# Where the probabilities of heads 0 to 3 get their division: ahead of the transpose, or in it

## The chip, the cores and the metric

The kernel runs on one core of one Trainium2 chip. Its time is the device time of one execution in microseconds (us); the number for a kernel is the median over its runs. The engines are TensorE (PE; its weight loads are listed as PEld), VectorE (DVE), ScalarE (ACT), GpSimd (POOL) and SyncE (SP, which here only issues transfers).

## The reference, cut to what matters

The reference is a two-layer encoder trunk over 256 tokens of 1024 channels in float32. Layer 0 mixes tokens with 8 heads of neighbourhood attention and 8 groups of Fourier mixing; layer 1 with a bidirectional mLSTM. Behind each stands a mixture of 32 experts. The change touches the attention of layer 0 alone, of which this is the core:

```python
s = jnp.einsum('brjqhd,brajchd->bhrjqac', qg, kg).astype(jnp.float32) * (dh ** -0.5) + bias[None]
s = jnp.where(col_valid[:, :, None, :], s, -jnp.inf)
p = jax.nn.softmax(s.reshape(*s.shape[:-2], kr * NA_KCB), axis=-1).reshape(s.shape)
o = jnp.einsum('bhrjqac,brajchd->brjqhd', p.astype(v.dtype), vg)
```

The softmax divides each row of exponentials by its sum, and the result is multiplied with V.

## The kernel before, in words

The weights of the experts (64 experts in two layers, three matrices of 2 MB each) pass through 11 slots of on-chip memory. SP issues their transfers in one fixed order and waits ahead of each until its slot is free; some of the slots are used during attention for other things. Layer 0's eighth piece (n = 7, L497) waits for all eight row maxima, piece 8 for the copy of the last attention output (`s_o`, L1315), pieces 9 and 10 for the out-projection, piece 11 for half of the first gate matrix (L506).

Attention takes 256 queries in two tiles (`qt`, or t) of 128 rows, against 256 keys. The steps of head h, each on an engine with an order written out by hand:

- TensorE: `scores` for two heads at once.
- DVE, `row_max(h)`: adds the bias while it moves the scores from PSUM into `P_a[h % 4]`, then takes the row maxima. Four such buffers exist, so heads 4 to 7 wait until the turn (`s_pT`) of the head four earlier is done.
- ScalarE, `exp_scores(h)`: two exponentials of 128x256, each with its row sums (L806).
- DVE, `inv_sum(h)`: reciprocals of the sums, `s_rl` (L1311).
- POOL, L656: two multiplications that scale the rows of both tiles in place, `s_pn`.
- TensorE, `probs_T(h)` (L1940): four transposes of 128x128 into a PSUM bank.
- ScalarE, `copy_probsT(h)` (L820): a copy of the bank to on-chip memory, with the queries' order turned round.
- TensorE, `times_v(hp)`: the product with V for two heads, then DVE's copy (L1315).

Between these, TensorE also does the Fourier mixing (`seq_dft`, `channel_dft`; their copies are L813 on ScalarE, L1321 on DVE) and the rows of the out-projection that need Fourier outputs alone. Its order runs scores(2), probs_T(0), two channel transforms, probs_T(1), scores(3), two channel transforms, probs_T(2), probs_T(3), times_v(0), and on. ScalarE's order before is exp(1), the last L813 copy, exp(2), copy_probsT(0), exp(3), copy_probsT(1), exp(4), copy_probsT(2), exp(5), copy_probsT(3), and on. Products of TensorE (`mm`, L1562; `product`, L1857; `turned`, L2014) are in float32. Line L736 is a copy with a scale per row that ScalarE does in the expert stage, L760 an activation without one.

Of the kernel before, what the change touches and what calls it, by code (L numbers as in the profile page):

```python
# [19 lines left out]
P = 128  # L20
# [3 lines left out]
ACT = mybir.ActivationFunctionType  # L24
# [4 lines left out]
T = 256  # L29
TT = T // P  # L30
DC = D // P
# [3 lines left out]
HEADS = 8  # L35
HP = HEADS // 2
# [106 lines left out]
def build(nc, a, out):  # L143
    ctx = ExitStack()
    with ctx:
# [3 lines left out]
        def sem(name):  # L149
            return ctx.enter_context(nc.semaphore(name))  # L150
# [19 lines left out]
        def carve(at, sizes):  # L170
            views, o = {}, 0
            for name, n in sizes:
                views[name] = at[:, o:o + n]
                o += n
            assert o <= at.shape[1], o
            return views

        area = mem[:, SLOTS * SLOT:SLOTS * SLOT + AREA]
# [13 lines left out]
        ident = cst[:, C_IDENT:C_TRI]  # L192
# [14 lines left out]
        def mbank(b):  # L207

            return psum[:, (b + 4) % 8, :]
# [95 lines left out]
        s_ex = sem("exp_done")  # L305
        s_rl = sem("inv_sum_ready")
        s_pn = sem("probs_normed")
        s_pT = sem("probsT_in_psum")
        s_pTc = sem("probsT_copied")
        s_pv = sem("pv_done")  # L310
# [4 lines left out]
        def moe_sems(l):  # L315
# [42 lines left out]

        half_k = DC // 2 * 512
        TS = {"T3": slot(6)[:, 0:half_k], "T2": slot(6)[:, half_k:2 * half_k]}  # L360
        A = {**carve(area, [("mixT", DC * T), ("PT0", TT * T), ("PT1", TT * T), ("PT2", TT * T), ("st", 160)]),
             **carve(slot(4), [("xnT", DC * T), ("sq", TT * D)]),
             **carve(slot(5), [("qkT", 8 * T), ("AB", 4 * 2 * T)]),
             **carve(slot(8), [("qk", TT * 1024), ("vf", TT * 1024)]),
# [29 lines left out]
        P_a = A["qk"].rearrange("p (b t k) -> p b t k", b=4, t=TT)  # L394
# [218 lines left out]
        @block.gpsimd  # L613
        def _(pool):
            def bcast(row, n):
                return row.rearrange("(o n) -> o n", o=1).broadcast_to([P, n])

            pool.wait_ge(s_load["x"], 16)
            pool.wait_ge(s_load["x_low"], 16)
            for t in range(TT):  # L620
                pool.tensor_copy(x3[:, t].rearrange("p (c q) -> p c q", c=DC),
                                 x_in[:, t].rearrange("p (q c) -> p c q", c=DC)).then_inc(s_xd, 1)
            pool.wait_ge(*arrived["A", 3])
            for r in range(2):
                for k in range(BIAS_ROWS):


                    base = (k + 5 - r) * REL_C + (REL_C // 2 - (GRID_W - 1))
                    src = bass.AP(tensor=a["ev_rel_bias"].tensor, offset=base,
                                  ap=[[1, GRID_W], [REL_SIZE, HEADS], [1, GRID_W]])  # L630
                    pool.dma_start(bias_a[GRID_W * r:GRID_W * (r + 1), k], src).then_inc(s_load["bias"], 16)

            pool.wait_ge(s_load["bias"], 16 * 2 * BIAS_ROWS)
            pool.wait_ge(s_load["lc0"], 16)
            every = A["bias"].rearrange("p (n k) -> p n k", k=GRID_W)
            pool.tensor_tensor(every, every, namask.unsqueeze(1).broadcast_to([P, BIAS_ROWS * HEADS, GRID_W]),
                               ALU.add).then_inc(s_biasm, 1)
            route = w_route[:, 0:2 * DC * ROUTE].rearrange("p (l c n) -> p l c n", l=2, c=DC)
            pool.memset(w_route[:, 2 * DC * ROUTE:], 0.0).then_inc(s_rw, 1)
            for l in range(2):  # L640
                pool.dma_start(route[:, l, :, 0:GROUPS],
                               a["moe_w_rg"][l].rearrange("(p c) n -> p c n", p=P)).then_inc(s_load["route"], 16)
                pool.dma_start(route[:, l, :, GROUPS:ROUTE],
                               a["moe_w_re"][l].rearrange("(p c) n -> p c n", p=P)).then_inc(s_load["route"], 16)
                pool.dma_start(b_route[:, l * ROUTE:l * ROUTE + GROUPS],
                               bcast(a["moe_b_rg"][l], GROUPS)).then_inc(s_load["route"], 16)
                pool.dma_start(b_route[:, l * ROUTE + GROUPS:(l + 1) * ROUTE],
                               bcast(a["moe_b_re"][l], EXPERTS)).then_inc(s_load["route"], 16)
            pool.dma_start(w_gates[:, :].rearrange("p (c n) -> p c n", c=DC),
                           a["od_w_in"][0, :, 3072:3104].rearrange("(p c) n -> p c n", p=P)).then_inc(s_load["gates"], 16)  # L650
            pool.dma_start(b_gates[:, :], bcast(a["od_gate_bias"][0], 32)).then_inc(s_load["gates"], 16)

            for h in range(HEADS):
                pool.wait_ge(s_rl, h + 1)
                for t in range(TT):
                    pool.tensor_scalar(P_a[:, h % 4, t], P_a[:, h % 4, t],  # L656
                                       A["st"][:, 64 + 2 * h + t:65 + 2 * h + t], None, ALU.mult).then_inc(s_pn, 1)

            pool.wait_ge(s_load["route"], 128)
            pool.wait_ge(s_load["gmoe"], 32)  # L660
            each = w_route[:, 0:2 * DC * ROUTE].rearrange("p (k n) -> p k n", n=ROUTE)
            pool.tensor_tensor(each, each, g_dealt[:, 0:2 * DC].unsqueeze(2).broadcast_to([P, 2 * DC, ROUTE]),
                               ALU.mult).then_inc(s_rw, 1)

            pool.wait_ge(used["B"], PIECES)
            pool.dma_start(C["lcst"], a["c_layer1"]).then_inc(s_load["lc1"], 16)  # L666
            pool.wait_ge(s_pp, 17)
            pool.wait_ge(s_ts, 11)
            pool.tensor_tensor(w_g1[:, lo], w_g1[:, hi], w_g1[:, lo], ALU.subtract).then_inc(s_cg, 1)
            pool.wait_ge(*arrived["C", 5])  # L670
            pool.wait_ge(s_pp, 18)
            pool.tensor_tensor(TC3, w_v1[:, hi], w_v1[:, lo], ALU.subtract).then_inc(s_cg, 1)
            pool.wait_ge(*arrived["C", 4])
            pool.wait_ge(s_cg, 2)
            pool.tensor_tensor(w_v1[:, lo], TC3, w_v0[:, lo], ALU.add).then_inc(s_cg, 1)
            pool.wait_ge(s_pp, 22)
            pool.wait_ge(s_ts, 12)
            pool.tensor_tensor(w_v1[:, lo], w_v1[:, hi], w_v1[:, lo], ALU.subtract).then_inc(s_cg, 1)
# [3 lines left out]
        def _(act):  # L682
# [99 lines left out]
            for b in range(2):  # L782
                act.wait_ge(used["A"], b + 1)
                nc.scalar.activation(u_block(0, b), mbank(2 * b), ACT.Copy,
                                     scale=inv_rms(0)).then_inc(s_ua["A"], 1)
# [17 lines left out]
            def exp_scores(h):  # L803
                act.wait_ge(s_mx, h + 1)
                for t in range(TT):
                    nc.scalar.activation(P_a[:, h % 4, t], P_a[:, h % 4, t], ACT.Exp,  # L806
                                         bias=A["st"][:, 80 + 2 * h + t:81 + 2 * h + t],
                                         accum_out=A["st"][:, 100 + 2 * h + t:101 + 2 * h + t]).then_inc(s_ex, 1)

            def copy_f1(c):  # L810

                act.wait_ge(s_f1, c + 1)
                nc.scalar.copy(AB[:, c, 0:2 * HALF], mbank(6 + c % 2)[:, 0:2 * HALF]).then_inc(s_f1c, 1)  # L813

            def copy_probsT(h):

                act.wait_ge(s_pT, h + 1)
                if h >= 4:
                    act.wait_ge(s_pv, h // 2 - 1)
                nc.scalar.copy(PT_a(h).rearrange("p (g j) -> p g j", j=GRID_W)[:, :, ::-1],  # L820
                               mbank(4 + h % 2).rearrange("p (g j) -> p g j", j=GRID_W)).then_inc(s_pTc, 1)

            copy_f1(0)
            copy_f1(1)
            exp_scores(0)
            copy_f1(2)
            exp_scores(1)
            copy_f1(3)
            exp_scores(2)
            copy_probsT(0)  # L830
            exp_scores(3)
            copy_probsT(1)
            exp_scores(4)
            copy_probsT(2)
            exp_scores(5)
            copy_probsT(3)
            exp_scores(6)
# [722 lines left out]
        def _(pe):  # L1560
            def mm(out_, lhsT, rhs, start=True, stop=True):
                return nc.tensor.matmul(out_, lhsT, rhs, start=start, stop=stop)  # L1562
# [369 lines left out]

            def probs_T(h):

                pe.wait_ge(s_pn, 2 * (h + 1))
                if h >= 2:
                    pe.wait_ge(s_pTc, h - 1)
                for kt in range(TT):
                    for qt in range(TT):
                        last = nc.tensor.transpose(mbank(4 + h % 2)[:, kt * T + qt * P:kt * T + (qt + 1) * P],  # L1940
                                                   P_a[:, h % 4, qt, kt * P:(kt + 1) * P], ident)
                last.then_inc(s_pT, 1)

            def out_rows(nb, t, chunks):
# [74 lines left out]
            for half, w_half, x_half in ((0, w_q[:, lo], xc_lo[0]), (1, w_q[:, hi], xc_hi[0])):  # L2019
                for c in range(DC // 2):  # L2020
                    pe.wait_ge(s_xTv, COPIES_BEFORE[2] + half * 4 + c + 1)
                    last = turned(half, w_half, x_half, True, (c,))
# [212 lines left out]
```

## Time and profile before

| | us |
|---|---|
| median of 3 runs (lowest to highest) | 1136.79 (1136.23 to 1137.77) |
| the profiled execution | 1133.44 |
| its span, first to last instruction | 1131.2 |
| TensorE busy, share of the span | 844.7, 75% |
| DVE busy | 284.6, 25% |
| ScalarE busy | 167.4, 15% |
| POOL busy | 60.7, 5% |
| HBM read over the span | 436.91 MB, 387 GB/s |

The shares are averages over stages with different limits. Attention lies between about 62 and 107 us of the span. Views that go with time (stretches, timelines) have to be read for that window; a line such as L1562 is a helper through which most products pass, so it has to be told apart by the shape of the tile and by its time. Matmul spans overlap, since they are pipelined, and a group's time in a timeline runs from the start of its first instruction to the end of its last.

### The profile page before, as it was taken

Reading aid. Unit: us, or ns where it says so; the run is one execution under the profiler, and the core shown is the slowest. Engines: PE = TensorE matmul, PEld = TensorE weight load, DVE = VectorE, ACT = ScalarE, POOL = GpSimd, SP = SyncE. Lnnn points to the kernel's source line nnn. Section 1 sums busy time; section 2 is a strip of 40 time slices with the busy share of each in tenths; the row PEclk is TensorE's granted clock in tenths of the full one; section 3 lists DMA queues with packets and bytes.
Section 4 is the critical chain, followed back from the end, with each engine's and each line's share of the span. In section 5 each row is a group of like instructions: output and inputs, shape, how many; then the busy total and the mean of one; then the engine's idle time right before and its main releaser. Section 6 shows DMA issues by size and latency. Waiting matters only on the chain.

```text
span 1131.2 us, 20636 instructions
## 1 busy us (share of the span) xinstructions
PE 844.7 (75%) x9249; PEld 506.3 (45%) x9249; DVE 284.6 (25%) x845; ACT 167.4 (15%) x459; POOL 60.7 (5%) x52
## 2 busy tenths in 40 slices
PE   9999996666576757666799999966666775665566
PEld 4454663334344434333684555634343442433343
DVE  3752521011012111010478645211110020111111
ACT  2141210001011000100313232101010010101011
POOL 1561000000000000000005000000000000000000
PEclk9999997888888887888999999989887696889888
DMA  9996799999999999999990697999999999999997
GB/s 341 329 351 260 319 428 427 426 428 426 427 427 426 427 428 425 426 428 427 395 368 15 260 375 283 426 428 426 427 427 426 427 427 427 426 427 427 426 428 286
DMA packets 46871, 439.29 MB, mean 388 GB/s; under 512 B 4736, under 2 KB 5984, under 8 KB 21952
## 3 DMA queue, kind: packets, MB, share of 16 engines
q1 hardware_dynamic: 44240, 433.96, 92.4%
q0 software_dynamic: 1088, 2.97, 1.3%
q8 instruction: 73, 1.20, 0.4%
q10 hardware_dynamic: 1456, 1.04, 0.3%
q14 instruction: 14, 0.11, 0.0%
HBM read 436.91 MB, written 1.05 MB: 387 GB/s over the span
## 4 chain that ended last, share of the span: by engine, by line
DMA 54%; PE 36%; DVE 5%; ACT 1%; SPq 1%; issue 1%; another core or an unknown queue 1%; POOL 0%; DVEq 0%; ACTq 0%
DMA mem<-in_moe_w_up 42%; PE psum L1562 26%; DMA mem<-in_od_w_in 4%; PE psum L1857 4%; DMA mem<-in_moe_w_down 3%; PE psum L1754 2%; DMA mem<-in_ev_w_in 2%; DMA mem<-in_moe_w_gate 2%; PE psum L2014 1%; PE psum L1746 1%; PE psum L1681 0%; PE psum L1583 0%; SPq L515 0%; DVE mem L1118 0%
## 5 line engine op out<-in xcount | busy, mean ns | idle before, releaser
L1562 PE MATMUL psum<-mem 128*32 128x256 f32 (+5 forms) x6856 | 556.6, 429 | 261.5 <-DMA mem<-in_moe_w_up 224.6
L1562 PEld LDWEIGHTS psum<-mem 128*32 128x32 f32 (+3 forms) x6856 | 295.0, 129 | 490.4 <-issue 392.8
L1161 DVE TENSOR_TENSOR mem<-psum,mem 128x128 f32<-128x128 f32 x62 | 18.1, 291 | 639.7 <-ACT mem L760 622.2
L760 ACT ACTIVATE mem<-psum 128x128 f32<-128x128 f32 x62 | 17.2, 277 | 511.3 <-PE psum L1562 511.3
L1754 PE MATMUL psum<-mem 32*128 32x256 f32 x1024 | 73.3, 400 | 3.0 <-ACT mem L766 2.0
L1857 PE MATMUL psum<-mem 128*128 128x512 f32 x168 | 74.6, 596 | 1.0 <-DVE mem L1361 0.7
L1562 PE MATMUL psum<-mem,x 128*128 128x128 f32 (+1 forms) x512 | 64.4, 287 | 7.2 <-DVE mem L1118 3.7
L1562 PEld LDWEIGHTS psum<-mem,x 128*128 128x128 f32 x512 | 62.7, 204 | 8.8 <-DVE mem L1118 4.5
L1754 PEld LDWEIGHTS psum<-mem 32*128 32x128 f32 x1024 | 46.2, 184 | 30.7 <-issue 23.4
L1857 PEld LDWEIGHTS psum<-mem 128*128 128x128 f32 x168 | 31.1, 190 | 40.1 <-issue 38.5
L1126 DVE TENSOR_SCALAR mem<-cst,mem 128x128 f32<-128x128 f32 x124 | 37.2, 342 | 20.7 <-PE psum L1746 20.6
L766 ACT COPY mem<-psum 128x256 f32<-128x256 f32 x62 | 23.1, 372 | 100.6 <-PE psum L1562 100.6
L762 ACT COPY mem<-psum 128x256 f32<-128x256 f32 x62 | 23.1, 372 | 66.3 <-PE psum L1746 66.2
L1746 PE MATMUL psum<-cst,mem 128*128 128x128 f32 x128 | 28.4, 304 | 3.2 <-ACT mem L746 3.2
L736 ACT ACTIVATE mem<-psum,g_dealt 128x128 f32<-128x128 f32 x64 | 18.2, 368 | 60.1 <-PE psum L1562 53.9
L2014 PE MATMUL psum<-mem 128*128 128x128 f32 x224 | 25.8, 276 | 0.1
L1162 DVE STREAM_TRANSPOSE mem<-mem 128x128 f32<-128x128 f32 x62 | 25.1, 405 | 2.1
L2014 PEld LDWEIGHTS psum<-mem 128*128 128x128 f32 x224 | 25.2, 192 | 0.7 <-issue 0.7
L1118 DVE TENSOR_SCALAR mem<-cst,mem,small 128x32 f32<-128x32 f32 x108 | 23.5, 295 | 7.4 <-PE psum L1754 7.4
L666 POOL DMA_DIRECT2D mem<-in_c_layer x1 | 0.6, 598 | 459.3 <-PE psum L1562 459.3
L1746 PEld LDWEIGHTS psum<-cst,mem 128*128 128x128 f32 x128 | 13.2, 143 | 23.8 <-issue 20.1
L1133 DVE TENSOR_SCALAR mem<-psum,g_dealt 128x128 f32<-128x128 f32 x64 | 18.0, 344 | 18.6 <-PE psum L1562 18.1
(223 smaller groups left out, 410.6 us busy)
## 6 DMA issues: line engine op xcount, KB each, us to landing
mem<-in_moe_w_gate SPq DMA_DIRECT2D x64, 2048.0 KB, 47.4
mem<-in_moe_w_up SPq DMA_DIRECT2D x64, 2048.0 KB, 48.1
mem<-in_moe_w_down SPq DMA_DIRECT2D x60, 2048.0 KB, 43.1
mem<-in_od_w_in SPq DMA_DIRECT2D x6, 2048.0 KB, 22.1
mem<-in_ev_w_in SPq DMA_DIRECT2D x3, 2048.0 KB, 18.6
mem<-in_moe_w_down SPq DMA_DIRECT2D x6, 1024.0 KB, 6.7
mem<-in_ev_w_out SPq DMA_DIRECT2D x2, 2048.0 KB, 25.5
mem<-in_od_w_out SPq DMA_DIRECT2D x2, 2048.0 KB, 16.8
```

The source lines that it names most:

```text
L736: nc.scalar.activation(xT_m[:, c], bank(6)[:, c * P:(c + 1) * P], ACT.Copy, scale=g_moe[l][:, c:c + 1]).then_inc(s["xT_a"], 1)
L762: nc.scalar.copy(M["GT"], bank(6)[:, 0:T]).then_inc(s["gtc"], 1)
L766: nc.scalar.copy(M["y"], bank(5)[:, 0:COLS]).then_inc(s["y"], 1)
L1118: ins = V.tensor_scalar(Ss_m[:, t, k], slotid[:, 0:CAP], rk3[:, t, e:e + 1], inv_rms(t), ALU.is_equal, ALU.mult)
L1126: V.tensor_scalar(Gs_m[:, t], slotid[:, 0:CAP].unsqueeze(1).broadcast_to([P, QUAD, CAP]), rk3[:, t, e:e + 1], G3[:, t, e:e + 1], ALU.is_eq ...
L1161: link(V.tensor_tensor(M["h"], src, M["sg"], ALU.mult))
L1162: V.transpose(hT_m, h_m).then_inc(done, 1)
L1562: return nc.tensor.matmul(out_, lhsT, rhs, start=start, stop=stop)
L1746: last = nc.tensor.transpose(bank(6)[:, t * P:(t + 1) * P], M["Gs"][:, t * P:(t + 1) * P], ident)
L1754: last = nc.tensor.matmul(bank(g)[:, t * COLS:(t + 1) * COLS], M["GT"][g * CAP:(g + 1) * CAP, t * P:(t + 1) * P], M["y"][g * CAP:(g + 1) * ...
L1857: last = nc.tensor.matmul(bank(b_), xs[:, c, :], w[:, c, :], start=first and c == 0, stop=True, skip_group_check=True)
L2014: last = nc.tensor.matmul(bank(b_)[:, k * P:(k + 1) * P], w[:, c, k * P:(k + 1) * P], xs[:, c, :], start=first and c == 0 and k == 0, stop ...
```

## The change

For heads 0 to 3 POOL no longer scales the probabilities. ScalarE writes the inverse sums of a head onto a diagonal: `diagonal(h)` copies the identity matrix twice (once per query tile) with the inverse sums as a scale per row. TensorE then turns the unscaled exponentials by a product with this diagonal in place of a transpose with the identity: rows^T times diag gives the turned and scaled tile at once. Heads 4 to 7 stay as they were; their counts on `s_pn` begin at zero. There is one diagonal of 2 x 128 columns, placed behind the small statistics, so `diagonal(h)` waits for the turn of head h - 1.

```diff
+        s_dg = sem("inv_sum_on_diagonal")
...
-        A = {**carve(area, [("mixT", DC * T), ("PT0", TT * T), ("PT1", TT * T), ("PT2", TT * T), ("st", 160)]),
+        A = {**carve(area, [("mixT", DC * T), ("PT0", TT * T), ("PT1", TT * T), ("PT2", TT * T), ("st", 160), ("diag", TT * P)]),
...
-            for h in range(HEADS):
+            for h in range(HP, HEADS):
                 pool.wait_ge(s_rl, h + 1)
...
+            def diagonal(h):
+
+                act.wait_ge(s_rl, h + 1)
+                if h:
+                    act.wait_ge(s_pT, h)
+                for t in range(TT):
+                    nc.scalar.activation(A["diag"][:, t * P:(t + 1) * P], ident, ACT.Copy,
+                                         scale=A["st"][:, 64 + 2 * h + t:65 + 2 * h + t]).then_inc(s_dg, 1)
+
             copy_f1(0)
             copy_f1(1)
             exp_scores(0)
             copy_f1(2)
             exp_scores(1)
+            diagonal(0)
             copy_f1(3)
             exp_scores(2)
             copy_probsT(0)
+            diagonal(1)
             exp_scores(3)
             copy_probsT(1)
+            diagonal(2)
             exp_scores(4)
             copy_probsT(2)
+            diagonal(3)
             exp_scores(5)
             copy_probsT(3)
...
-                pe.wait_ge(s_pn, 2 * (h + 1))
+                if h < HP:
+                    pe.wait_ge(s_dg, 2 * (h + 1))
+                else:
+                    pe.wait_ge(s_pn, 2 * (h - HP + 1))
                 if h >= 2:
                     pe.wait_ge(s_pTc, h - 1)
                 for kt in range(TT):
                     for qt in range(TT):
-                        last = nc.tensor.transpose(mbank(4 + h % 2)[:, kt * T + qt * P:kt * T + (qt + 1) * P],
-                                                   P_a[:, h % 4, qt, kt * P:(kt + 1) * P], ident)
+                        to = mbank(4 + h % 2)[:, kt * T + qt * P:kt * T + (qt + 1) * P]
+                        rows = P_a[:, h % 4, qt, kt * P:(kt + 1) * P]
+                        if h < HP:
+                            last = mm(to, rows, A["diag"][:, qt * P:(qt + 1) * P])
+                        else:
+                            last = nc.tensor.transpose(to, rows, ident)
                 last.then_inc(s_pT, 1)
```

`HP` is 4, `TT` 2, `P` 128.

## Rows read from the trace of the kernel before

**Rows 1.** Stretches: start:end, length, busy of PE PEld DVE ACT POOL, clock, DMA share, GB/s.

```profile
90.00:95.00 5.00, 5.00 (x21) 2.42 (x20) 0.42 (x1) 0.59 (x1) 3.31 (x4) 1.00 1.01 433
95.00:100.00 5.00, 5.00 (x16) 2.37 (x15) 0.00 (x0) 2.07 (x3) 0.00 (x0) 1.00 0.09 33
...
120.00:125.00 5.00, 4.96 (x34) 3.65 (x33) 4.00 (x22) 0.30 (x2) 0.00 (x0) 1.00 0.28 121
...
130.00:160.00 30.00, 28.84 (x483) 18.52 (x478) 7.86 (x28) 5.12 (x16) 0.00 (x0) 1.00 1.01 424
...
400.00:500.00 100.00, 61.58 (x798) 35.27 (x790) 13.12 (x46) 8.29 (x25) 0.00 (x0) 0.81 1.01 427
```

**Rows 2.** Waits of SP's queue over the span: total us, times, longest.

```profile
SPq L497 <- DVE mem L1315: 23.4, 1, 23.4
```

**Rows 3.** Timeline of SP's queue: start, us, queue, line, transfer.

```profile
80.04 0.33 SPq L497 DMA_DIRECT2D mem<-in_moe_w_up  x1
103.75 0.33 SPq L497 DMA_DIRECT2D mem<-in_moe_w_down  x1
...
126.45 0.33 SPq L507 DMA_DIRECT2D mem<-in_moe_w_down  x1
```

**Rows 4.** Chain that ended last, 55 to 220 us: start, us, what.

```profile
75.43 1.83 POOL mem L656 x2
...
82.61 0.44 PE psum L1940 x4
...
157.87 31.77 DMA mem<-in_moe_w_up
```

**Rows 5.** TensorE's timeline, attention: start, us, operation, count, idle before and its releaser.

```profile
70.07 0.66 PE L1940 MATMUL psum<-cst,mem 128*128 128x128 f32 x4 [0.94 <-POOL mem L656]
70.56 1.95 PE L1562 MATMUL psum<-mem 128*128 128x129 f32 x16
72.35 0.60 PE L1940 MATMUL psum<-cst,mem 128*128 128x128 f32 x4
...
75.83 0.60 PE L1940 MATMUL psum<-cst,mem 128*128 128x128 f32 x4
77.31 0.66 PE L1940 MATMUL psum<-cst,mem 128*128 128x128 f32 x4 [0.88 <-POOL mem L656]
77.89 4.71 PE L1562 MATMUL psum<-mem 128*64 128x256 f32 x16
82.44 0.60 PE L1940 MATMUL psum<-cst,mem 128*128 128x128 f32 x4
```

**Rows 6.** POOL's timeline, attention.

```profile
68.18 3.63 POOL L656 TENSOR_SCALAR mem<-mem 128x256 f32<-128x256 f32 x4 [4.99 <-DVE mem L1311]
73.13 1.82 POOL L656 TENSOR_SCALAR mem<-mem 128x256 f32<-128x256 f32 x2 [1.32 <-DVE mem L1311]
...
78.53 1.82 POOL L656 TENSOR_SCALAR mem<-mem 128x256 f32<-128x256 f32 x2 [1.28 <-DVE mem L1311]
```

**Rows 7.** ScalarE's groups by shape, 62 to 157 us: count, busy us, mean ns, idle before.

```profile
L806 ACT ACTIVATE mem<-mem 128x256 f32<-128x256 f32 x16 | 8.0, 502 | 0.4 <-DVE mem L1306 0.3
...
L736 ACT ACTIVATE mem<-psum,g_dealt 128x128 f32<-128x128 f32 x8 | 2.3, 368 | 6.3 <-PE psum L1562 3.2 <-PE psum L1681 3.1
...
L760 ACT ACTIVATE mem<-psum 128x128 f32<-128x128 f32 x4 | 1.1, 277 | 12.3 <-PE psum L1562 12.3
```

**Rows 8.** ScalarE's timeline, first gather of the experts' rows.

```profile
125.42 1.14 ACT L736 ACTIVATE mem<-psum,g_dealt 128x128 f32<-128x128 f32 x4 [3.08 <-PE psum L1681]
```

**Rows 9.** TensorE's timeline, projection of layer 1.

```profile
569.97 14.54 PE L2014 MATMUL psum<-mem 128*128 128x128 f32 x128
```

**Rows 10.** ScalarE's timeline, attention.

```profile
69.03 0.36 ACT L813 COPY mem<-psum 128x258 f32<-128x258 f32 x1
...
76.47 0.58 ACT L820 COPY mem<-psum 128x512 f32<-128x512 f32 x1 [1.91 <-PE psum L1940]
76.95 0.51 ACT L806 ACTIVATE mem<-mem 128x256 f32<-128x256 f32 x1
```

## The prediction

> **What bounds the kernel now.** I read the stretches first. While experts run, from about 130 us on, the DMA engines are never free: 424 to 427 GB/s at a share of 1.01, with TensorE's granted clock at 1.00 in one stretch and 0.81 in another, and TensorE below full in both [rows 1]. There the end is set by when the stream of expert weights starts, not by an engine. Before that it is the other way round. In attention the DMA share is 1.01 until 95 us, then 0.09 at 95 to 100 us and 0.28 at 120 to 125 us [rows 1]: the stream has run out of free slots. The transfers that end these holes wait 23.4 us for the copy of the last attention output, L1315 [rows 2], and are issued at 103.75 us, and at 126.45 us, when half of the first gate matrix has been used [rows 3]. Both stand behind TensorE's order of work. So a microsecond that TensorE's path through attention gains or loses is one of the whole time, as long as the holes are longer than the shift; they are.
>
> Where does that path run in attention? The chain of waits goes over POOL's two multiplications of head 3 (75.43 us plus 1.83), and later joins the stream of weights at 157.87 us [rows 4]. In TensorE's order of time there are two idle spots, 0.94 us ahead of the turn of head 0 (70.07 us) and 0.88 us ahead of that of head 3 (77.31 us), both released by POOL [rows 5]. From the first product with V (77.89 us) on, its rows have no idle until the out-projection, and its clock is 1.00, the level of 2.4 GHz [rows 1, 5]. So the change is worth what it does to the start of that product.
>
> **The change, part by part.**
>
> *POOL's multiplications of heads 0 to 3 go.* These are 8 instructions of 0.91 us; a head's two take 1.82 us [rows 6]. As waits they cost only the two idle spots; heads 1 and 2 hid them.
>
> *ScalarE gets two copies of 128x128 per head, from the on-chip memory, with a scale per row.* Nearest in the trace is L736, a copy of that size with such a scale, out of PSUM: 0.368 us for one [rows 7], and four in 1.14 us [rows 8], so they follow at (1.14 - 0.368) / 3 = 0.257 us. A pair is ready 0.368 + 0.257 = 0.63 us after its start; call this p. Lower bound: L760, without that scale, 0.277 us [rows 7]; with the same overlap of 0.11 us p = 0.277 + 0.167 = 0.44. Upper bound: two exponentials L806, of twice the width, end to end, 2 x 0.502 [rows 7], p = 1.00. I take 0.63, because size and scale are L736's. The function is a copy, as in the DFT copies that stand between exponentials without a table load, so none is added.
>
> *TensorE turns with a product.* A transpose is one instruction; a head's four show as x4 in 0.60 us [rows 5]. A float32 product is two passes, so four become eight. The same shape, 128 rows, 128 columns, new weights each time, is L2014: 128 passes in 14.54 us, 0.114 us each [rows 9]. Four more passes are 4 x 0.114 = 0.454 us per head; call this c. Lower bound: as much again as the four transposes hold in the chain, 0.44 [rows 4]. Upper bound: the channel transform's 16 passes in 1.95 us [rows 5], 4 x 0.122 = 0.49. A cost of nothing is excluded by that row too: it is eight products, and shows 16 passes one after another.
>
> The Trainium skill ("TensorE: Matmul & The Clock Gate", Terms) says that transpose mode makes float32 four times faster, which speaks against turning by a product: by that it would cost four transposes and not two. The rows of L2014 and of the transposes say two. What four would give stands among the rivals.
>
> Now the path in order of time.
>
> Head 0. The inverse sums are there by 68.18 us, when POOL starts on them [rows 6]. ScalarE comes to the new pair where its copy L813 starts now, 69.03 us [rows 10]. Ready at 69.03 + 0.63 = 69.66; TensorE 0.05 later (as behind POOL now, 75.43 + 1.83 to 77.31 [rows 4, 5]): 69.71 us instead of 70.07, 0.36 gained. In general p - 0.99.
>
> Head 1. TensorE comes to it at 72.35 - 0.36 + 0.45 = 72.44 us. Head 0's turn ends at 69.71 + 0.60 + 0.45 = 70.8; ScalarE copies it, takes the second pair 0.48 us later (the distance of the same copy from its successor, 76.47 to 76.95 [rows 10]), and has it ready at about 71.9: not late, by 0.5 us. Queued behind the pair is the exponential of head 3, about 0.5 us later; its inverse sum is only wanted by DVE after the row maxima of head 5, so nobody waits.
>
> Head 2. Turn of head 1 until 72.44 + 0.60 + 0.45 = 73.5, copy 0.48, pair ready at 74.6 (its inverse sums are there by 73.13 [rows 6]); TensorE comes at 75.83 - 0.36 + 0.91 = 76.38 us. Not late, by 1.7 us. Only the passes count.
>
> Head 3. Here the new order bites. The diagonal has one buffer, so this pair waits for head 2's turn, and in ScalarE's order it also stands behind the copy of head 2's probabilities, which waits for the same turn. That ends at 76.38 + 0.60 + 0.45 = 77.43 us (before: 75.83 + 0.60 = 76.43). Then 0.04 until the copy starts (76.43 to 76.47 now), 0.48 until ScalarE takes the next instruction, p = 0.63, and 0.05 to TensorE: 1.20 us of idle TensorE, where 0.88 stood for POOL. Head 3 is turned at 78.63 us instead of 77.31 and takes 0.45 longer: the product with V starts at about 79.66 instead of 77.89.
>
> Sum: (p - 0.99) + 4c + (p + 0.57 - 0.88) = 2p + 4c - 1.30 = 1.26 + 1.82 - 1.30 = **+1.8 us**. With both lower bounds 0.88 + 1.76 - 1.30 = +1.3, with both upper 2.00 + 1.96 - 1.30 = +2.7.
>
> *POOL starts with head 4.* That head's inverse sums come after DVE's row maxima of head 6, which wait for the turn of head 2, 1.0 us later than now. POOL began it at 78.53 and was done at 80.35 us, for a turn at 82.44 [rows 5, 6]; now about 81.4 for 84.2. Nothing.
>
> *DMA.* The transfer issued at 80.04 us [rows 3] waits for the last row maxima and goes some 1.3 us later; the engines are full until 95 us all the same, so that costs nothing. The one at 103.75 and all behind it go 1.8 us later, into holes that are open.
>
> The profiled execution takes 1133.44 us, the span of 1131.2 and 2.2 around it; it becomes 1135.2. The median of the runs is 3.35 us above it, and the same shift on it gives 1136.79 + 1.8 = **1138.6 us**.
>
> **The rivals.**
>
> *The product costs four transposes* (slower beyond doubt). c = 3 x 0.44 = 1.32: 1.26 + 5.28 - 1.30 = +5.2, 1142.0 us. It decides once a pass of this shape takes over 0.145 us: c is then 0.58, and the sum passes 0.2%. Against it: 128 passes of that very shape at 0.114 us.
>
> *Faster: the second passes hide.* If they ran under the weight loads (c = 0) and p were 0.44, the sum is 0.88 - 1.30 = -0.4, 1136.4 us. It decides where 4c falls under 1.30 - 2p, which is 0.04 at p = 0.63 and 0.42 at 0.44. For it: TensorE loads its weights beside its products. Against it: the 16 passes in 1.95 us. Even so hardly anything is won, because head 3 waits for ScalarE as long as it did for POOL.
>
> *The shift is taken up later, 1136.8 us.* The stream would have to be late at 126.45 us for a reason of its own. For it: it also waits for DVE and ScalarE between 107 and 126 us, and these could have slack. Against it: a DMA share of 0.28 just ahead, so no transfer is left over that could cover 1.8 us, and a TensorE without idle after 77.89 us.
>
> **How the numbers follow.** Chances: forecast 0.78, four transposes 0.06, taken up later 0.10, passes hide 0.06. The forecast's own range is +1.3 to +2.7, 1138.1 to 1139.5 us. A measurement of this kernel can tell about 0.2%, 2.3 us, from no change. So the forecast lies mostly within that. Slower by over 0.2% (above 1139.1): a quarter of the forecast, where p and c are both near their upper bounds or a wait at head 1 joins them (0.20), four transposes (0.06), and 0.04 for what I don't see. Faster by over 0.2% needs -2.3 us, which no case gives: 0.04 for scatter and the unseen. Within: 0.66. The range takes in the case without a shift, the forecast's own range and a microsecond of scatter above it, and leaves out the four transposes and a part of the hidden passes: 1136.5 to 1140.6 us.
>
> **What would show it.** Right: the turn of head 0 at about 69.7 us; x8 passes in some 1.05 us at each of heads 0 to 3; ScalarE's copy of head 2 at 77.5 us and about 1.2 us of idle TensorE ahead of head 3, released by ScalarE; the product with V at 79.7; the transfer behind L1315 at 105.5 us. Wrong: a pair that takes over 0.9 us, an idle spot ahead of head 1 or 2, passes at another spacing, or a stream that starts at 126.5 in spite of a late attention.

## The result, and the profile after

Over 20 runs each, in turns on the same chips, the changed kernel takes 1137.16 us and the kernel before 1136.11 us in the median. The ratio is 1.0014, with a 95% interval of 1.0008 to 1.0020: 1.6 us slower (0.9 to 2.3). It is an estimate of its own, here and in the table below, and not the quotient of the two medians, which differ by 1.05 us; that too lies in the interval. The change makes the kernel a little slower, and that is clear of noise though under 0.2%.

The forecast was +1.8 us on the median of the first three runs: 1138.6 us, its own range 1138.1 to 1139.5, with a wider range of 1136.5 to 1140.6 around the other cases. Measured is 1137.16. That lies in the wide range and below the forecast's own: 0.7 us of the difference is the kernel before, whose median over 20 runs is 1136.11 where the three had 1136.79. The wide range also holds the case without any shift (1136.8), so the time alone decides nothing about the mechanism. The interval of the ratio and the times inside the span do.

The profiled execution is 2.8 us above that of before (1136.23 to 1133.44), within what single runs scatter. So times inside the span are compared from a point ahead of the change that all kernels share: ScalarE's table load for the exponentials, at 65.49 us before and 65.45 us after.

```profile
65.49 1.28 ACT L806 ACT_TABLE_LOAD   x1
```

First TensorE's timeline in attention, to be held against [rows 5]. The eight passes of a product have the shape and the helper of the channel transforms, so they melt into one group with them; what is to be seen is where the groups start and the idle in front.

```profile
69.72 7.78 PE L1576 MATMUL psum<-mem 128*128 128x128 f32 x64 [0.63 <-ACT mem L830]
78.77 5.80 PE L1576 MATMUL psum<-mem 128*128 128x128 f32 x24 [1.26 <-ACT mem L830]
84.41 0.60 PE L1962 MATMUL psum<-cst,mem 128*128 128x128 f32 x4
```

Head 0 is turned 0.35 us earlier than before (69.72 to 70.07; 0.31 if counted from the table load), with 0.63 us of idle where 0.94 stood. Then 64 passes run without a gap: heads 0 to 2 and all that lies between them. Ahead of head 3 there are 1.26 us of idle, where POOL caused 0.88. Head 4 comes at 84.41 instead of 82.44. The product with V lies inside the group of 24; in the kernels that show it apart it starts 4.55 to 4.56 us ahead of head 4 (77.89 to 82.44 before), which puts it at about 79.86 us, an estimate, where 79.66 was forecast.

ScalarE's timeline, against [rows 10]: the pairs are L830, the copies of the turned probabilities L821.

```profile
65.45 1.28 ACT L807 ACT_TABLE_LOAD   x1
...
69.00 0.68 ACT L830 ACTIVATE mem<-cst,mem 128x128 f32<-128x128 f32 x2
...
71.40 0.69 ACT L830 ACTIVATE mem<-cst,mem 128x128 f32<-128x128 f32 x2
...
77.54 0.58 ACT L821 COPY mem<-psum 128x512 f32<-128x512 f32 x1 [1.78 <-PE psum L1576]
78.02 0.69 ACT L830 ACTIVATE mem<-cst,mem 128x128 f32<-128x128 f32 x2
```

ScalarE waits 1.78 us for the turn of head 2, copies, then writes head 3's diagonal. So the turn of head 2, its copy and the pair stand in a row ahead of head 3's turn. The chain of waits now runs through just that place, where it ran over DVE and POOL before ("issue" is time for which the profile shows no wait; here ScalarE is still in the copy that starts at 77.54):

```profile
77.56 0.46 issue
78.02 0.70 ACT mem L830 x2
78.72 0.04 issue
78.77 5.80 PE psum L1576 x24
```

SP's queue shows the shift arriving in the transfers, against [rows 3]: 103.75 became 105.71, and 126.45 became 128.41.

```profile
105.71 0.33 SPq L498 DMA_DIRECT2D mem<-in_moe_w_down  x1
...
128.41 0.33 SPq L508 DMA_DIRECT2D mem<-in_moe_w_down  x1
```

And in the stretches, against [rows 1], the hole at 95 to 100 us is as before, that ahead of 130 us is later, and the stream behind it is full again:

```profile
95.00:100.00 5.00, 5.00 (x15) 2.49 (x16) 0.42 (x1) 0.91 (x2) 0.27 (x1) 1.00 0.10 39
...
125.00:130.00 5.00, 5.00 (x84) 4.11 (x83) 3.93 (x21) 2.42 (x5) 0.00 (x0) 1.00 0.16 28
130.00:160.00 30.00, 28.84 (x483) 18.95 (x485) 7.86 (x28) 4.91 (x16) 0.00 (x0) 1.00 1.00 418
...
400.00:500.00 100.00, 62.41 (x830) 35.91 (x821) 13.13 (x46) 8.29 (x25) 0.00 (x0) 0.81 1.01 427
```

### The profile page after: what moved, and what is told of

Its sections match the earlier page's. It is cut to its first block, busy times and chain, and to the rows that moved or that the text cites. A ratio compares the mean times of both kernels' runs of the same rounds, so it can differ in the third digit from the quotient of the medians.

```text
span 1134.1 us, 20671 instructions
## 1 busy us (share of the span) xinstructions
PE 852.7 (75%) x9265; PEld 510.8 (45%) x9265; DVE 285.4 (25%) x845; ACT 169.5 (15%) x467; POOL 53.5 (5%) x44
## 3 DMA queue, kind: packets, MB, share of 16 engines
HBM read 436.91 MB, written 1.05 MB: 386 GB/s over the span
## 4 chain that ended last, share of the span: by engine, by line
DMA 51%; PE 41%; DVE 3%; another core or an unknown queue 1%; issue 1%; ACT 1%; SPq 1%; DVEq 0%
DMA mem<-in_moe_w_up 40%; PE psum L1576 30%; DMA mem<-in_moe_w_down 7%; PE psum L1871 5%; DMA mem<-in_od_w_in 4%; PE psum L1768 2%; PE psum L2035 1%; PE psum L1760 1%; PE psum L1597 0%; PE psum L1695 0%; DVE mem L1132 0%; SPq L516 0%; SPq L498 0%; DVE x L1015 0%
## 5 line engine op out<-in xcount | busy, mean ns | idle before, releaser
L1576 PE MATMUL psum<-mem 128*32 128x256 f32 (+4 forms) x6888 | 568.3, 434 | 258.4 <-DMA mem<-in_moe_w_up 223.7
L1576 PEld LDWEIGHTS psum<-mem 128*32 128x32 f32 (+1 forms) x6888 | 302.8, 130 | 491.7 <-issue 391.7
```

## The experiments

Two numbers stand for each: the shift on the path, that is the time from ScalarE's table load to the issue of the transfer behind L1315, less that of the kernel before (103.75 - 65.49 = 38.26 us); and the ratio of whole times to the kernel before, with its interval. The first is one execution but free of what happens later; the second is the whole, with an interval of 0.7 to 1.5 us to either side.

| kernel | shift on the path, us | ratio (interval) | in us |
|---|---|---|---|
| changed kernel | +2.00 | 1.0014 (1.0008 to 1.0020) | +1.6 |
| waits alone, division left out | +0.17 | not comparable | |
| waits alone, constant in place of the sums | +0.17 | 1.0006 (0.9995 to 1.0017) | +0.7 |
| passes alone | +0.92 | 1.0010 (1.0001 to 1.0019) | +1.1 |
| head 3's diagonal early | +0.47 | 1.0010 (1.0001 to 1.0019) | +1.1 |
| 40 transposes more | +4.37 | 1.0037 (1.0024 to 1.0050) | +4.2 |
| pairs twice | +5.10 | 1.0045 (1.0032 to 1.0058) | +5.1 |
| pairs twice, again | +3.49 | 1.0043 (1.0029 to 1.0056) | +4.9 |
| pairs twice, idle filled | +3.49 | 1.0041 (1.0028 to 1.0054) | +4.7 |
| scaling shared | -1.23 | 0.9987 (0.9978 to 0.9996) | -1.5 |
| scaling shared, ScalarE ahead | -1.14 | 0.9982 (0.9973 to 0.9991) | -2.0 |

**The waits alone.** From the changed kernel, the product becomes a transpose again; diagonals are written and waited for.

```diff
-                        if h < HP:
-                            last = mm(to, rows, A["diag"][:, qt * P:(qt + 1) * P])
-                        else:
-                            last = nc.tensor.transpose(to, rows, ident)
+                        last = nc.tensor.transpose(to, rows, ident)
```

> The changed kernel with transposes for all heads: the diagonals are written and waited for but not multiplied, so the division of heads 0 to 3 is left out. The waits alone. Path theory: 2 x 0.69 - 1.30 = +0.1 us at the product with V; head 0 at 69.7, head 3 at 77.3 us; ratio 1.0000 to 1.0001. Rival (ScalarE's pairs and order are what costs): +1.5 to +2.0 us, ratio 1.0014.

The shift on the path is +0.17 us. The whole time is 2883.71 us: without the division the rows go to experts in other counts, and the loop for further rounds runs 66 times instead of 2 (its copies, L747, stand x528 in the trace against x16). So it says nothing of the change, and was run once more with a constant in ScalarE's copy of the turned probabilities:

```diff
-                nc.scalar.copy(PT_a(h)...
+                nc.scalar.activation(PT_a(h)..., ACT.Copy, scale=0.1 if h < HP else 1.0)
```

> The changed kernel with transposes for all heads, the diagonals written and waited for but not multiplied; heads 0 to 3 are divided by a constant 10 in ScalarE's copy in place of their own sums, so that the rows go to experts in counts like the reference's. The same waits as in the kernel with the division left out, now with a whole time that can be compared. Path theory: the transfer behind L1315 0.1 to 0.2 us later than before, ratio 1.0001. Rival (ScalarE's pairs and order are what costs): 1.5 to 2.0 us, ratio 1.0014.

Again +0.17 on the path, and 1.0006 with an interval that holds 1. TensorE's timeline of this kernel shows the two waits unchanged from the changed kernel, 0.64 and 1.26 us, and the product with V nearly where it was before: 78.13 to 77.89 us, with a table load at 65.55 and not 65.49, so 0.18 us later:

```profile
69.82 0.66 PE L1960 MATMUL psum<-cst,mem 128*128 128x128 f32 x4 [0.64 <-ACT mem L831]
...
72.14 0.66 PE L1960 MATMUL psum<-cst,mem 128*128 128x128 f32 x4
...
77.54 0.66 PE L1960 MATMUL psum<-cst,mem 128*128 128x128 f32 x4 [1.26 <-ACT mem L831]
78.13 4.71 PE L1577 MATMUL psum<-mem 128*64 128x256 f32 x16
```

So waiting for ScalarE's diagonals costs about what waiting for POOL's multiplications did: what is won ahead of head 0 is lost ahead of head 3. About 0.1 of the 0.17 us belongs to this kernel alone. Without the longer passes TensorE comes to head 1 sooner, and head 1 starts at 72.14 us, just behind its pair (on ScalarE from 71.40 to 72.09), and takes 0.66 in place of 0.60 us, as heads do behind a wait; no idle is listed there. In the changed kernel TensorE is later and does not meet it. So the passes are what is left of the 2.00 us: 1.83 (less 0.17) to 1.93 (less 0.07), 0.46 to 0.48 us for each of four heads.

**The passes alone.** From the kernel before, POOL and all:

```diff
-                        last = nc.tensor.transpose(...
+                        if h < HP:
+                            last = mm(to, rows, ident)
+                        else:
+                            last = nc.tensor.transpose(to, rows, ident)
```

> The kernel before, POOL and all, but heads 0 to 3 turned by a product with the identity in place of a transpose: the passes alone. Path theory: 0.51 us more per head (as the changed kernel shows between heads 3 and 4); POOL's 0.94 us ahead of head 0 stays, its 0.88 us ahead of head 3 is filled by the three heads before; start of the product with V 4 x 0.51 - 0.88 = +1.2 us, ratio 1.0010. Rival (the second passes hide, and the cost is ScalarE's pairs and order): +0.1 us or less, ratio 1.0000.

Shift +0.92 us, ratio 1.0010. Its timeline of TensorE shows the passes apart, since the product reads the constant:

```profile
70.09 1.16 PE L1562 MATMUL psum<-cst,mem 128*128 128x128 f32 x8 [0.93 <-POOL mem L656]
71.08 1.95 PE L1562 MATMUL psum<-mem 128*128 128x129 f32 x16
72.87 1.06 PE L1562 MATMUL psum<-cst,mem 128*128 128x128 f32 x8
...
76.81 2.10 PE L1562 MATMUL psum<-cst,mem 128*128 128x128 f32 x16
78.84 4.71 PE L1562 MATMUL psum<-mem 128*64 128x256 f32 x16
```

Head 1 goes from 0.60 to 1.06 us, so 0.46 for four passes. Behind a wait it is 0.50: from head 0 to the channel transforms 71.08 - 70.09 = 0.99 us, where it was 70.56 - 70.07 = 0.49. POOL's wait at head 3 is gone from view: TensorE comes there later than POOL is done. 4 x 0.46 - 0.88 = 0.96, measured 0.92. The +1.2 that was expected took 0.51 for every head, which is what head 3 shows behind its wait in the changed kernel. The passes do not hide.

**Head 3's diagonal early.** From the changed kernel; each diagonal lies where the head's own probabilities go later, so none waits for a turn.

```diff
-                if h:
-                    act.wait_ge(s_pT, h)
...
-                    nc.scalar.activation(A["diag"][:, t * P:(t + 1) * P], ident, ACT.Copy,
+                    nc.scalar.activation(PT_a(h)[:, t * P:(t + 1) * P], ident, ACT.Copy,
...
-            copy_probsT(2)
-            diagonal(3)
+            diagonal(3)
+            copy_probsT(2)
...
-                            last = mm(to, rows, A["diag"][:, qt * P:(qt + 1) * P])
+                            last = mm(to, rows, PT_a(h)[:, qt * P:(qt + 1) * P])
```

> The changed kernel, with head 3's diagonal written ahead of the copy of head 2's probabilities; each head's diagonal lies where its probabilities will go, so no diagonal waits for the turn before it. Path theory (the time is TensorE's passes plus what it waits for): the idle 1.26 us of TensorE ahead of head 3 goes, the passes stay; the product with V starts 0.7 us later than in the kernel before, where the changed kernel has 2.0; ratio to before about 1.0006 and 1.2 us under the changed kernel. Rival (the passes alone are what costs, and whatever stands at head 3 is cover for something else on DVE or POOL): another wait takes the place of the idle spot, start of the product stays 1.5 to 2.0 us late, ratio 1.0014.

TensorE then has one wait left, and 88 passes without a gap where the changed kernel had 64, a hole and 24:

```profile
69.64 13.32 PE L1574 MATMUL psum<-mem 128*128 128x128 f32 x88 [0.63 <-ACT mem L828]
82.79 0.60 PE L1960 MATMUL psum<-cst,mem 128*128 128x128 f32 x4
```

The shift falls to +0.47 us, 1.53 less than in the changed kernel; +0.7 was expected, since the idle that went was listed with 1.26. Nothing took its place. In the whole time the difference to the changed kernel is too small for these intervals (1.0010 to 1.0014). Even with the better order the product does not reach the kernel before: four heads of passes cost more than POOL's two waits.

**What a microsecond of TensorE is worth at the end.** The kernel before with a known delay:

```diff
+                if h == 3:
+                    for k in range(40):
+                        last = nc.tensor.transpose(mbank(4 + h % 2)[:, T + P:2 * T],
+                                                   P_a[:, h % 4, 1, P:2 * P], ident)
                 last.then_inc(s_pT, 1)
```

> The kernel before with 40 more transposes by TensorE behind head 3's, into the same bank: a known delay on TensorE's path, to measure what a microsecond there is worth at the end. 40 x 0.11 = 4.4 us. Path theory: the transfer behind L1315 is issued 4.4 us later and the whole time grows by as much, ratio 1.0039. Rival (the stream of weights or a later stage takes part of the shift up): issue 4.4 us later, but less than 3 us at the end, ratio under 1.0026.

```profile
77.35 0.66 PE L1940 MATMUL psum<-cst,mem 128*128 128x128 f32 x4 [0.88 <-POOL mem L656]
77.84 4.53 PE L1944 MATMUL psum<-cst,mem 128*128 128x128 f32 x40
82.31 4.71 PE L1562 MATMUL psum<-mem 128*64 128x256 f32 x16
```

4.37 us on the path, 4.2 us (2.7 to 5.7) at the end. Full passing-on fits; a loss of more than 1.7 us on the way does not. The rival (under 3 us at the end) is left a sliver, 2.7 to 3.0.

**ScalarE's pairs twice.** From the changed kernel, each pair is first written to another place:

```diff
-                for t in range(TT):
-                    nc.scalar.activation(A["diag"]...
+                for to, done in ((PT_a(h), s_d2), (A["diag"], s_dg)):
+                    for t in range(TT):
+                        nc.scalar.activation(to[:, t * P:(t + 1) * P], ident, ACT.Copy,
...
```

> The changed kernel with each pair of copies written twice (the first into the place where the head's probabilities will go, and not used): doubles ScalarE's part p and leaves the passes. Path theory: 0.60 us more ahead of head 0 and again ahead of head 3, and some 0.2 us ahead of head 1, whose pair now comes late: the transfer behind L1315 1.3 to 1.5 us later than in the changed kernel, 3.3 to 3.5 later than before; ratio to before 1.0029. Rival (ScalarE has room, the passes alone count): as the changed kernel, 2.0 us, ratio 1.0014 to 1.0018.

It came out at +5.10 us, well over what was expected. TensorE's timeline and the stretches of 1 us show where:

```profile
70.42 8.10 PE L1579 MATMUL psum<-mem 128*128 128x128 f32 x64 [1.22 <-ACT mem L833]
80.37 7.42 PE L1579 MATMUL psum<-mem 128*128 128x128 f32 x24 [1.85 <-ACT mem L833]
```

```profile
80.00:81.00 1.00, 0.63 (x4) 0.63 (x5) 0.34 (x3) 1.00 (x5) 0.52 (x1) 0.79 1.05 442
81.00:82.00 1.00, 1.00 (x6) 0.97 (x5) 0.00 (x0) 0.30 (x2) 1.00 (x2) 0.50 1.04 442
...
83.00:84.00 1.00, 1.00 (x6) 0.24 (x2) 0.93 (x3) 0.88 (x4) 0.00 (x0) 0.50 0.99 426
84.00:85.00 1.00, 1.00 (x4) 0.49 (x3) 0.55 (x3) 0.00 (x0) 0.20 (x1) 1.00 1.07 459
```

Behind head 3's wait, 1.85 us long here, TensorE's granted clock stood at 0.50, the level of 1.2 GHz, until 84 us. The 24 passes from head 3 on took 7.42 us and not 5.80. I took the idle for the cause and filled it (the wait for the copy that frees head 3's bank moves ahead of the filling):

```diff
+                if h == 3:
+                    for k in range(10):
+                        nc.tensor.transpose(mbank(4 + h % 2)[:, 0:P], ident, ident)
                 if h < HP:
                     pe.wait_ge(s_dg, 2 * (h + 1))
```

> The kernel with each pair written twice, and ten transposes of the identity by TensorE (1.1 us, into head 3's own bank, overwritten) in the 1.85 us in which it waits for head 3's diagonal. In the kernel without them the granted clock stood at 0.50 from about 80.8 to 84 us, right behind that wait, and head 3 and the product with V took 1.6 us longer. If that wait's idle is what brought the clock down: it stays at 1.00 here, the 24 passes from head 3 on take 5.8 us in place of 7.4, and the transfer behind L1315 comes 3.3 to 3.6 us after that of the kernel before in place of 5.1; ratio 1.0030. If the clock fell for another reason (what ran before, or chance): still 5 us, ratio 1.0045.

The clock stayed at 1.00 and the shift was +3.49 us. The ten transposes left 0.76 us of the wait idle:

```profile
78.26 1.25 PE L1956 MATMUL psum<-cst 128*128 128x128 f32 x10
80.27 5.80 PE L1579 MATMUL psum<-mem 128*128 128x128 f32 x24 [0.76 <-ACT mem L833]
```

But the same kernel as at first, unfilled, run beside it,

> The kernel with each pair written twice once more, on the same chip as the one whose idle is filled: the clock at 0.50 behind head 3's wait and 5 us if the idle brings it down each time; 3.4 us and 1.00 if it was chance; ratio 1.0045 or 1.0030.

kept its clock too, behind the same 1.85 us. TensorE's timeline of that second execution:

```profile
70.45 8.10 PE L1579 MATMUL psum<-mem 128*128 128x128 f32 x64 [1.22 <-ACT mem L833]
80.40 5.80 PE L1579 MATMUL psum<-mem 128*128 128x128 f32 x24 [1.85 <-ACT mem L833]
```

So the theory that this idle brings the clock down each time is refuted: the clock fell behind it in one of two profiled executions, and whether the idle had a part in that stays open. The filling moved neither the path (3.49 in both) nor the whole time (1.0041 and 1.0043). Whether it guards against the lower clock is open too. The whole times do not say how often the clock fell: both are 1.2 to 1.4 us above the path's 3.49, with 3.49 inside their intervals, and they can't be told from the first batch's 1.0045. At the clock of 1.00 the pairs give what was expected: idle of 1.22 and 1.85 us instead of 0.63 and 1.26, and some 0.3 us ahead of head 1 (8.10 to 7.78), 1.5 us together.

**A version that beats both.** The waits alone cost 1.8 us of idle in the kernel before, and need no product. POOL's multiplications are shared out instead: ScalarE takes the second tile of head 0, DVE both tiles of head 3, where it would otherwise wait.

```diff
...
             exp_scores(1)
+            act.wait_ge(s_rl, 1)
+            nc.scalar.activation(P_a[:, 0, 1], P_a[:, 0, 1], ACT.Copy, scale=A["st"][:, 65:66]).then_inc(s_p0, 1)
             copy_f1(3)
...
             inv_sum(3)
+            dve.wait_ge(s_rl, 4)
+            for t in range(TT):
+                V.tensor_scalar(P_a[:, 3, t], P_a[:, 3, t], st[:, 70 + t:71 + t], None, ALU.mult).then_inc(s_p3, 1)
             copy_f2(1)
...
```

> The kernel before with transposes throughout, and POOL's two waits shortened another way: the second tile of head 0 is scaled by ScalarE beside POOL's first, and both tiles of head 3 by DVE. Path theory: no passes added; head 0 at 69.6 instead of 70.07, head 3 at about 76.1 instead of 77.31 us; the product with V 1.2 to 1.3 us earlier, ratio 0.9989. Rival (the two idle spots are not what holds the path, something else is as late): within 0.3 us of the kernel before, ratio 0.9998 to 1.0000.

```profile
69.68 0.63 PE L1955 MATMUL psum<-cst,mem 128*128 128x128 f32 x4 [0.54 <-ACT mem L833]
...
75.41 1.20 PE L1955 MATMUL psum<-cst,mem 128*128 128x128 f32 x8
76.66 4.72 PE L1571 MATMUL psum<-mem 128*64 128x256 f32 x16
```

Heads 2 and 3 are one group of eight transposes, and the product with V comes at 76.66 instead of 77.89 us. The ratio is 0.9987 (0.9978 to 0.9996). DVE's two multiplications take 0.61 us together, where POOL needs 1.82. With ScalarE's tile ahead of the exponentials of head 1,

> The kernel with shared scaling (head 0's second tile by ScalarE, head 3 by DVE), with ScalarE's tile ahead of the exponentials of head 1 and not behind them. Path theory with DVE next: head 0 is turned at about 69.2 to 69.4 instead of 69.7 us, but head 3 stays where DVE ends it (about 75.9 us), so the product with V gains 0.0 to 0.1 us: 1.2 to 1.3 us ahead of the kernel before, ratio 0.9988. Rival (head 0 still holds the path): 1.5 us ahead, ratio 0.9986.

head 0 is turned at 69.30 us with no idle listed, and heads 2 and 3 take 1.39 us instead of 1.20, from a start no earlier (75.45): on the path it is worth nothing more, -1.14 to -1.23, since DVE now ends head 3. TensorE's weight loads (PEld) show that wait, 0.18 us in the first of the two kernels and 0.37 in the second:

```profile
75.95 0.42 PEld L1955 LDWEIGHTS psum<-cst,mem 128*128 128x128 f32 x4 [0.18 <-DVE mem L1343]
```

```profile
76.18 0.42 PEld L1955 LDWEIGHTS psum<-cst,mem 128*128 128x128 f32 x4 [0.37 <-DVE mem L1343]
```

The whole time, 0.9982 (0.9973 to 0.9991), can't be told from the other's. Both are faster than the kernel before by their intervals, and so than the changed kernel.

## Why the prediction was right

It was right in direction, size and mechanism: +2.00 on the path and +1.6 (0.9 to 2.3) in the whole time against +1.8. The interval leaves out the rivals (+5.2, no shift, -0.4). Step by step:

- *TensorE's path sets the time, one for one.* The transfers behind the attention moved by 1.96 us, and 40 transposes more cost at the end what they cost on the path, within 1.5 us; one for one is shown no closer than that.
- *Passes, c = 0.454 us per head.* Measured 0.46 for a head that TensorE comes to without a wait (1.06 less 0.60) and 0.50 to 0.51 behind one, just over the upper bound of 0.49. Two heads of each make 1.93, 0.11 more than the sum's 1.82. The rivals by which they hide, or cost four transposes, fall with the kernel that has the passes alone: +0.92, where they would have given none or over 4 us.
- *A pair, p = 0.63.* Measured 0.68 and 0.69. The nearest row read from PSUM, this copy reads from the on-chip memory; whether that is the reason is not shown. It enters twice, so 0.12 us of the sum was missing there. With the 0.11 of the passes that makes up the difference between the sum (1.78) and the 2.00 on the path.
- *Head 0 at 69.71, head 3 behind the copy of head 2 with 1.20 us of idle.* Measured 69.72, and 77.54 for the copy (77.47 forecast), 1.26 us of idle, released by ScalarE. That head 0 agrees to 0.01 us is luck: the pair took 0.05 longer, and this execution's times lie 0.04 earlier. The wait alone was worth 1.53 us when it was taken away; the sum had it by times of start, so it did not go wrong by that.
- *Heads 1 and 2 not late.* No idle ahead of either: head 1's pair was ready at 72.09 us, 0.2 later than forecast and still ahead of TensorE, which comes there at about 72.5 (69.72 + 0.99 + 1.79, an estimate from the kernel with the passes alone).
- *Waits alone, 2p - 1.30.* With the measured p this is +0.07; two kernels show +0.17, of which about 0.1 is head 1's, as said above.
- *POOL for head 4 and the DMA at 80 us cost nothing.* POOL ended head 4 at 81.29 us for a turn at 84.41. The transfer went at 81.74 us, 1.7 and not 1.3 us later: the last row maxima wait for the end of head 3's turn, which was forecast 1.77 later, and not for its start, 1.32 later. The share stayed full until 95 us all the same.
- *The shift is taken up later.* Had 1.8 us of the 4.37 been taken up, 2.57 would be left, just outside the 2.7 to 5.7 of the 40 transposes; and the changed kernel's own interval leaves out no shift. One argument against this rival was misread: TensorE is not without idle after 77.89 us. In the kernel before it waits 1.11 us for DVE behind the out-projection:

```profile
115.73 1.09 PE L1583 MATMUL psum<-cst,x 128*128 128x128 f32 x8 [1.11 <-DVEq L1005]
```

That gives nothing back, because the shift is there on both sides of it: the transfers at 109.77 and 126.45 us both come 1.96 us later.

What the sum left out is the clock. It held at 1.00 in attention in the profiled execution of the changed kernel, but one kernel with a longer wait at the same place lost 1.6 us to it in one profiled execution of two.

## What to carry to other kernels

To fold a scaling into a transpose turns it into a product, and a float32 product took twice the passes here: weigh those against the wait that goes, not against the work that goes from the other engine, and only on the engine that sets the path. When a step moves to another engine, ask what stands ahead of it in that engine's order: here the new pair stood behind a copy that waited for the very turn before it, so one wait was bought with another. A short wait for a slow engine was better shortened here by giving part of its work to whichever engine was idle at that moment, for 1.2 us on the path.

## What the runs showed of the hardware that was not expected

- A wait of TensorE that is listed with 1.26 us was worth 1.53 us when it went, 0.27 more. Part of it is head 3's own passes, which take 0.05 more behind a wait. The rest would fit the modelled ends of matmuls, by which a gap between a group's end and the next start is shorter than the time lost between starts; TensorE's weight loads list the same wait with 1.45 us.
- Behind the same 1.85 us of idle TensorE's clock stood at 1.00 in one execution and at 0.50 for some 3 us in the other, with the same program: 1.6 us, about as much as the whole change.
- Scaling a 128x256 float32 tile in place by a column: POOL 0.91 us, ScalarE 0.50, DVE 0.61 for two.
